# Three more places for the weights of the second layer's experts

### What does this kernel compute?

```python
def hier_moe(t, rg_w, rg_b, re_w, re_b, w1, w3, w2):
    ...
    eid = g_sel[:, None] * EXPERTS_PER_GROUP + top_i
    combine = jnp.sum(jax.nn.one_hot(eid, N_EXPERTS) * p_e[..., None], axis=1)
    out = jnp.zeros_like(t)
    for e in range(N_EXPERTS):                      # 16
        h = jax.nn.silu(t @ w1[e]) * (t @ w3[e])    # (1024, 512) each
        out = out + combine[:, e:e + 1] * (h @ w2[e])   # (512, 1024)
    return out
```

### Which lines change?

The 48 expert loads of the second layer get six places ("homes"): the three slots of the ring, and three stretches of buffers that the output product is the last to read (two in R3, one in R1). The places are taken in turn by the number of the load. Each spare place has a semaphore of its own. XG moves up within R3 and GTS to YA, as their old columns are now part of a place. SyncE waits, behind the stores of the token rows, for the second half of the output product; the fourth to sixth load wait for nothing more, and each further one waits for the product that read its place six loads before.

```diff
+HOMES = 6
...
-        XG = [R3[:, 512 * i:512 * i + 512].rearrange("p (k n) -> p k n", k=KD) for i in range(2)]
-        GTS = R3[:, 1024:1280].rearrange("p (k n) -> p k n", k=FE)
+        XG = [R3[:, 8192 + 512 * i:8704 + 512 * i].rearrange("p (k n) -> p k n", k=KD) for i in range(2)]
+        GTS = YA[:, 1, 256:512].rearrange("p (k n) -> p k n", k=FE)
+        SPARE = [R3[:, 0:SLOT], R3[:, SLOT:2 * SLOT], R1[:, 2048:2048 + SLOT]]
...
+        spare_loaded = [sem(f"spare_loaded{i}") for i in range(HOMES - SLOTS)]
...
+        last_loads = [n for n, (key, _) in enumerate(loads) if key[0] and key[1] in ("W1", "W3", "W2")]
+
+        def home_of(n):
+
+            i = n - last_loads[0]
+            turn, h = i // HOMES, i % HOMES
+            if h >= SLOTS:
+                return SPARE[h - SLOTS], spare_loaded[h - SLOTS], 16 * turn + 16
+            first = last_loads[h]
+            return ring[:, first % SLOTS, :], slot_loaded[first % SLOTS], loaded_at[first] + 16 * turn
+
         def wait_slot(eng, key, more=0):
             n = load_no[key]
+            if n in last_loads:
+                _, loaded, value = home_of(n)
+                eng.wait_ge(loaded, value)
+                return
             eng.wait_ge(slot_loaded[n % SLOTS], more + loaded_at[n])
 
         def slot(key):
+            if load_no[key] in last_loads:
+                return home_of(load_no[key])[0]
             return ring[:, slot_of(key), :]
...
+                    loaded = home_of(load_no[(l, what, i)])[1] if l else slot_loaded[slot_of((l, what, i))]
                     sp.dma_start(slot((l, what, i)).rearrange("p (k n) -> p k n", k=kk),
-                                 expert_source(l, what, e, "(p k) n -> p k n")) \
-                        .then_inc(slot_loaded[slot_of((l, what, i))], 16)
+                                 expert_source(l, what, e, "(p k) n -> p k n")).then_inc(loaded, 16)
...
                 if l:
-                    for n in range(load_no[(l, "W1", 1)] + 1, len(loads)):
-                        wait_product(loads[n - SLOTS][0])
+                    for t in range(T):
+                        wait_full(sp, (l, "OUT", 1, t))
+                    for n in last_loads[SLOTS:]:
+                        if n >= last_loads[HOMES]:
+                            wait_product(loads[n - HOMES][0])
                         load_expert(*loads[n][0][1:])
```

### Where does the old version spend its time?

How to read it: one execution, slowest core, us unless ns; L and a number is a source line. 1 busy time by engine, 2 the same in 40 slices (tenths; PEclk the granted TensorE clock), 3 DMA queues, 4 the chain that set the end, 5 groups by cost and what they waited for, 6 DMA issues and landing times.

```text
span 1826.4 us, 23363 instructions
## 1 busy us (share of the span) xinstructions
PE 1551.4 (85%) x8561; PEld 1160.5 (64%) x8561; DVE 876.2 (48%) x1371; ACT 702.9 (38%) x1206; POOL 463.3 (25%) x414
## 2 busy tenths in 40 slices
PE   4978888998999999959999994768979984888884
PEld 1446666766888886737777773557759973545452
DVE  1364333687422443429989896663863643000002
ACT  0232332444242332228888883343435541111110
POOL 0045642000332342011111104653006561111011
PEclk7688989999999999969999996888999996999997
DMA  9871212000121336769999995322003540999995
GB/s 330 296 215 61 93 46 92 1 1 1 47 93 54 131 141 219 279 256 360 382 378 379 367 376 178 121 93 93 1 1 139 185 184 32 386 416 402 403 406 214
DMA packets 87384, 358.38 MB, mean 196 GB/s; under 512 B 8349, under 2 KB 12958, under 8 KB 74740
## 3 DMA queue, kind: packets, MB, share of 16 engines
q1 hardware_dynamic: 76364, 334.41, 48.3%
q0 software_dynamic: 10192, 22.58, 3.9%
q10 hardware_dynamic: 728, 0.05, 0.0%
HBM read 350.42 MB, written 17.07 MB: 201 GB/s over the span
## 4 chain that ended last, share of the span: by engine, by line
PE 36%; DMA 11%; DVE 7%; POOL 2%; issue 2%; ACT 2%; SPq 0%; POOLq 0%; DVEq 0%; ACTq 0%
PE bank L2117 24%; DMA ring<-in_exp_w 8%; PE bank L2548 4%; PE bank L2090 3%; PE bank L2522 2%; DMA xrows<-R 1%; PE bank L2451 1%; DVE HT L1500 1%; DVE R L1820 1%; POOL HS L988 1%; DVE NMX L1809 1%; POOL parts_r L1013 1%; PE bank L2291 1%; PE bank L2220 1%; DMA R<-yrows,GIDX 1%
## 5 line engine op out<-in xcount | busy, mean ns | idle before, releaser
L2117 PE MATMUL bank<-parts_r 128*112 128x512 f32 (+2 forms) x1380 | 330.4, 381 | 5.0 <-issue 2.2
L1013 POOL TENSOR_TENSOR parts_r<-ring,parts_r 128x512 fp32r<-128x512 f32 x145 | 201.2, 1388 | 516.9 <-ACT parts_r L1159 508.5
L2117 PEld LDWEIGHTS bank<-parts_r 128*112 128x112 f32 (+1 forms) x1380 | 236.0, 183 | 64.6 <-issue 2.8
L2117 PE MATMUL bank<-HT_r,parts_r 128*128 128x512 f32 (+1 forms) x752 | 187.8, 341 | 4.5 <-POOL parts_r L1013 3.6
L2016 DVE TENSOR_TENSOR parts_r<-ring,parts_r 128x1024 fp32r<-128x1024 f32 x144 | 170.6, 1221 | 25.0 <-ACT parts_r L1356 24.2
L1159 ACT CAST parts_r<-ring 128x512 fp32r<-128x512 f32 x185 | 114.9, 621 | 133.0 <-PE bank L2117 129.5
L1356 ACT CAST parts_r<-ring 128x1024 fp32r<-128x1024 f32 x144 | 149.0, 1053 | 25.1 <-PE bank L2117 20.6
L2117 PEld LDWEIGHTS bank<-HT_r,parts_r 128*128 128x128 f32 x752 | 130.4, 192 | 22.4 <-POOL parts_r L1013 6.5
L952 POOL DMA_INDIRECT R<-xrows,IDX x32 | 32.1, 1002 | 385.6 <-PE bank L2510 184.2
L2522 PE MATMUL bank<-ring,R 128*64 128x256 f32 x1024 | 118.8, 385 | 12.6 <-ACT R L1411 12.3
L2117 PE MATMUL bank<-rows_r,parts_r 128*112 128x512 f32 (+1 forms) x476 | 128.7, 352 | 0.0
(11 more groups left out here) (282 smaller groups left out, 2636.2 us busy)
## 6 DMA issues: line engine op xcount, KB each, us to landing
ring<-in_exp_w SPq DMA_DIRECT2D x96, 2048.0 KB, 10.7
ring<-in_ada_w SPq DMA_DIRECT2D x24, 2048.0 KB, 11.4
ring<-in_w_in SPq DMA_DIRECT2D x22, 2048.0 KB, 8.5
ring<-in_w_branch SPq DMA_DIRECT2D x6, 2048.0 KB, 7.8
ring<-in_w_out SPq DMA_DIRECT2D x4, 2048.0 KB, 8.1
ring<-in_w_in SPq DMA_DIRECT2D x4, 1024.0 KB, 9.0
xrows<-R SPq DMA_DIRECT2D x6, 512.0 KB, 13.6
X<-in_x SPq DMA_DIRECT2D x2, 1024.0 KB, 11.5
```

Source lines behind the costliest of these rows:

```text
L1013: link(nc.gpsimd.tensor_tensor(dst[:, 1, :], chunk_weights(l, i), dst[:, 0, :].bitcast(F32), ALU.subtract), gate_low, high_no(l, i) - vect ...
L2117: ins = mm(dst, a[p], b[q], start=(first and i == 0), stop=(last and i == 2))
```

### What were the times without the change?

| | |
|---|---|
| median of 3 runs | 1825.33 us (1814.75 to 1827.53) |
| profiled execution | 1828.26 us, span 1826.4 us |
| mean granted clock of TensorE | 0.912 |
| busy share of the span | PE 85%, DVE 48%, ACT 38%, POOL 25% |

### What did the forecast say?

Weight loads were taken to bound the second layer's experts; three loads moved into idle DMA time save 16 us, delayed small transfers give back 5.5: 1825.3 - 16 + 5.5 = 1815 us, range 1807 to 1823.

### Faster or slower?

Run time stayed within half a per cent, down by 0.47%.

The change makes the kernel slightly faster: 1814.81 us median (1805.06 to 1820.65, 20 runs) against 1825.38 us (1812.86 to 1829.61, 20 runs), a ratio of 0.9953 with a 95% interval of 0.9935 to 0.9971, or 5 to 12 us. Single executions of one kernel differ by more than that, as the two ranges show, so the size of the effect is taken from the ratio; the pair of traces shows where it comes from. The profiled execution has a span of 1813.1 us against 1826.4. Of these 13.3 us some 1.9 lie ahead of the change: the first store of token rows is issued at 1523.62 us against 1525.48, and nothing up to there was changed. So both traces are read from that store on.

What follows compares the result with a forecast made beforehand.

Steps and rivals of the forecast that it cites:

- What bounds the stretch: Second layer's experts: bound by weight loads, DMA always busy from 1560 us; nearly idle (0.26) in 1520 to 1560.
- The price of a load: Second layer's weight loads: 5.2 us each by rate, 5.5 us counted to the last but one output product; three worth 16 us.
- The 20 us that the prediction left behind the last product: End of the kernel: the 20 us behind the last product stay as they are.
- What is given back: Ahead of the first product: scatter and index read stretch under the three loads, first product and first of 42 loads 5.5 us later.
- a factor of 2.4: Stretch of scatter (2.10 us) and index read (1.84), taken from a gather's 8.1 us under weight traffic against 3.31.
- That TensorE can follow: Second layer's experts: TensorE has 13 to 14 us of work per expert against 16 of loads, so it keeps up.

### Why was the prediction right?

1825.3 - 16 + 5.5 = 1815 us was forecast, with a range of 1807 to 1823, and 1814.81 was measured. That the two agree to 0.2 us is luck: single executions of the changed kernel lie between 1805 and 1821 us. The forecast gain of 10.5 us lies inside the 5 to 12 us of the timed ratio. The terms behind it held for the loads and in part for what is given back.

**What bounds the stretch: right.** The prediction said that the second layer's experts are bound by the loads of their weights, while the DMA engines are nearly idle ahead of them, as all slots are full and the next load waits for the first product. With the change 45 loads behind the first product became 42, and the stretch from the first of them to the last output product went from 247.15 to 229.07 us. It is the number of loads that counts, and neither the number of places nor the moved buffers: with six places but no load ahead of the first product the kernel took 1824.37 us, a ratio of 1.0004 (0.9977 to 1.0030) to the kernel before.

**The price of a load: right.** 5.5 us were forecast for one load and 16 us for three. From the first load behind the first product to the landing of the last one are 245.0 us for 45 loads before and 228.6 us for 42 after: 5.44 us each in both, and 16.4 us less. The stretch to the last output product is shorter by 18.1 us; the other 1.7 us are TensorE's. In the trace of the kernel before, the output product ahead of the last one ran at a granted clock of 0.68 and took 5.30 us in place of 3.68, so the last one started 2.1 us behind its load, against 0.5 with the change. Whether the change has a part in that, no run shows; that clock differs from trace to trace. The 20 us that the prediction left behind the last product are 22.6 us before and 23.2 after, and so cancel nearly.

**What is given back: the size right by luck, its make-up wrong.** The prediction stretched the scatter of the slot table (2.10 us) and the read of the indices (1.84) by a factor of 2.4, together 5.5 us, as both would run under the three loads. The delay was 6.1 us. But the scatter alone lost 5.1 (7.24 us), more than the 2.9 that the factor gives it, and the index read 0.2 (2.00) in place of 2.6, the gather 0.1: the loads were all but through when the index read began. The prediction had them run for some 16 us from 1529 us on; the DMA engines are full up to 1543 us, and the read that the chain waits for begins at 1543.16. The factor was that of a gather of up to 64 rows of 4 KB, and the scatter is another kind of transfer, of 128 entries of 8 bytes; that one error made up for the other was luck. The last part, 0.7 us, is TensorE: its first two hidden products took 9.33 us in place of 8.59, at a granted clock of 0.55 in the first 5 us, against 0.70. It had stood idle for 21.8 us in place of 16.4. In the three other kernels whose scatter took 2.1 us these products took 8.43 to 8.53 us at a clock of 0.72 to 0.73, and with each spare place used once, where the scatter was slow too (6.46 us), 9.79 us at 0.50; so the low clock goes with the delay in all six traces, but no run changes the idle time alone. That a transfer of 1 KB is slowed by bulk traffic was shown by moving the traffic: with the three loads issued at 1505 us, ahead of the token stores, the scatter took 2.12 us, the delay was gone, and the kernel took 1802.57 us (ratio 0.9897, 0.9862 to 0.9931).

The Trainium skill has a rule for this in "DMA: Bandwidth & Descriptors", section "Queues, rings and completion order": each DMA engine takes turns between the queues that have work, and changes only after a whole packet of several descriptors. The trace agrees as far as it goes: the scatters come by another queue (GpSimd's) than the weights (SyncE's), and each landed after 6.1 to 7.2 us while loads were still running. The first, issued at 1531.05 us behind all three loads, landed at 1537.2, while the second load landed at 1538.9 and the third at 1544.3; so a scatter doesn't wait for the end of the loads ahead of it. That it waits for turns, and how many descriptors pass in one, no run here shows.

**That TensorE can follow: right, but short of a condition.** 13 to 14 us of work per expert were forecast, and TensorE ran through an expert in 13.6 us (first hidden products at 1562.42 and 1576.03) against some 16 of loads. The prediction didn't say that a head start of three loads has to be kept until TensorE has caught up, at 1628 us. With each spare place used once, and only the three slots of the ring from then on, the DMA engines stood nearly idle again from 1568 to 1580 us (0.24), and the kernel took 1820.65 us, 0.9996 (0.9972 to 1.0019) of the kernel before. Both are needed: loads in the hole, and places to keep them ahead.

**The main cause of the outcome**, then: three of 45 weight loads moved into a stretch in which DMA was idle, which is worth 16.4 us in the saturated stretch, and 6.1 us were given back, 5.1 of them because the three loads ran under the scatter that the first expert waits for. The net of 10.3 us (12.0 in the pair of traces, with the 1.7 us of TensorE's clock at the end) stands beside 5 to 12 us by the timed ratio.

For TensorE's part the Trainium skill ("TensorE: Matmul & The Clock Gate", section "What's actually happening") says that the clock is gated to 1.2 GHz when the engine is idle, and activity releases it. The trace agrees: TensorE's last product ahead of the experts ends at 1527.5 us, the granted clock is 0.50, or 1.2 GHz, from 1529 us until the gather has landed (1549.3), and it is 1.00 from 1556 us on, some 5 us behind the start of the hidden products.

The windows of the kernel after show it (after the window and its length: busy time of PE, PEld, DVE, ACT and POOL, the granted clock, the DMA share, GB/s):

```profile
1531.00:1535.00 4.00, 0.00 (x0) 0.00 (x0) 1.80 (x11) 0.00 (x0) 3.04 (x3) 0.50 1.00 426
...
1541.00:1543.00 2.00, 0.00 (x0) 0.00 (x0) 0.00 (x0) 0.00 (x0) 0.46 (x1) 0.50 1.01 426
1543.00:1546.00 3.00, 0.00 (x0) 0.00 (x0) 0.17 (x1) 0.00 (x0) 0.78 (x3) 0.50 0.15 49
...
1551.00:1556.00 5.00, 4.70 (x24) 3.05 (x26) 0.00 (x0) 1.44 (x2) 0.95 (x1) 0.52 0.16 41
1556.00:1561.00 5.00, 5.00 (x48) 3.47 (x45) 0.33 (x1) 0.38 (x1) 0.00 (x0) 1.00 0.58 174
```

The same lines show when the loads end: 426 GB/s up to 1543 us, 49 behind it.

### What carries over to other kernels?

Where a stretch is bound by loads, look for idle DMA time ahead of it: each 2 MB load moved there was worth 5.4 us here, as long as enough places keep the lead until the compute engine has caught up. Then look at which small transfers of a dependent chain run in that same time, and issue the bulk ahead of them: by the traces the same three loads were worth 12.0 us when issued behind the token stores and 18.3 us ahead of them (10.3 and 16.6 without the 1.7 us of the low clock in the trace of the kernel before), and by the timed ratios 5 to 12 and 13 to 25 us.

### What did the hardware show beyond what was expected?

A scatter of 128 table entries (1 KB) went from 2.1 us to 6.1 to 7.2 us under full weight traffic, a factor of 2.9 to 3.4, more than that of a gather of up to 64 rows of 4 KB under such traffic (3.31 us to a median of 8.6, a factor of 2.6). In microseconds these two lose 4 to 5. But it is no fixed sum either: the scatter of an expert's output rows takes 2.4 to 2.6 us behind the last load and a median of 10.6 us under the loads, a loss of 8 us. A price read from one kind of transfer doesn't carry over to another, as a factor or as a sum.
